# A hybrid attention and HGRN2 layer on eight cores: three bias strips instead of two double buffers, stores issued later, and the inverse deviation from a root and a reciprocal instead of a power

## The diff under test

There are five parts.

- The bias: `strip` keeps the tile of block 1 for three pairs of heads in turn, `bias0` is one buffer for the masked tile of block 0. The strips of pairs 0, 1 and 2 are loaded before the attention, and that of pair 3 as soon as pair 0 has passed. `lowest` waits for its own tile, no more for both of its pair.
- The stores of the prompt's keys and values are issued by GpSimd behind the fourth masking and six of the weights' rests, not behind the second masking. The bias of the cached part comes in four transfers instead of eight.
- The rest of every piece of output weights is made by GpSimd, and none by VectorE. ScalarE rounds the first two pieces one unit earlier.
- The projection of B's half starts with channel group 0 in unit 8, and its banks are dealt anew. The turns of the cached part are moved within the fifth unit.
- The inverse deviation: ScalarE takes the root of the variance, VectorE its reciprocal r, and GpSimd makes one Newton step r(1.5 - 0.5 r r v) of four small operations. ScalarE also takes a root of one column, written to `warm`, ahead of the squares. Before it was one power on GpSimd, (v)^(-0.5).

The reading of keys of dilation 4 in the score product is the same in both kernels.

```diff
@@ -308,9 +308,9 @@
              ("vd", [P, 2, NDENSE // P, P], F32), ("v16", [P, 2, NCLS, P], F32),
-             ("bias", [P, 2, 2, NBLK, UW], F32), ("S0", [P, HB, DB], F32), ("khnS", [P, DB], F32)],
-            [("till_bias", [P, 2 * KD * (XWIDE + OWN) + K4 + 2 * NDENSE + 2 * NCLS * P], F32),
-             ("z", [P, KD, OWN], F32), ("sums", [P, 2, OWN], F32), ("sq", [P, 2, OWN], F32), ("inv", [P, OWN], F32)],
+             ("strip", [P, 3, 2, UW], F32), ("bias0", [P, 2, UW], F32), ("S0", [P, HB, DB], F32), ("khnS", [P, DB], F32)],
+            [("till_bias", [P, 2 * KD * (XWIDE + OWN) + K4 + 2 * NDENSE + 2 * NCLS * P + 2 * UW], F32),
+             ("z", [P, KD, OWN], F32), ("sums", [P, 2, OWN], F32), ("sq", [P, 2, OWN], F32), ("inv", [P, OWN], F32), ("var", [P, OWN], F32), ("step", [P, OWN], F32)],
             [("till_fdv", [P, 2 * KD * (XWIDE + 2 * OWN) + 2 * KD * P], F32), ("expand_r", [P, HALF], F32R)])
@@ -436,9 +437,9 @@
         CBANK = 1
-        zb_banks = (1, 1, 2, 3, 4, 5, 1, 2)
-        za_banks = (6, 7, 3, 4, 5, 1, 2, 6)
-        MEAN, SQUARE = 7, 3
+        zb_banks = (1, 2, 3, 4, 5, 1, 2, 3)
+        za_banks = (6, 7, 4, 5, 1, 2, 3, 6)
+        MEAN, SQUARE = 7, 4
@@ -763,15 +764,12 @@
                     if j == 0:
-                        pe.wait_ge(wo_lo, NG // 2)
-                        pe.wait_ge(wo_lo_odd, NG // 2)
+                        pe.wait_ge(wo_lo, NG)
                         pe.wait_ge(blo_done, NBLK + 1)
...
                     elif j == 1:
-                        pe.wait_ge(zb_kept, 1)
-                    elif j == 2:
                         pe.wait_ge(p_done, NH)
-                    elif j >= 6:
+                    elif j >= 5:
                         pe.wait_ge(zb_kept, j - 4)
@@ -781,8 +779,7 @@
                     if j == 0:
-                        pe.wait_ge(wo_lo, KD // 2)
-                        pe.wait_ge(wo_lo_odd, KD // 2)
+                        pe.wait_ge(wo_lo, KD)
                         pe.wait_ge(alo_done, NP + 1)
@@ -866,28 +863,29 @@
                         cache_scores(1)
-                    if u == 5:
-                        cache_turn(1)
                     if u == 6:
...
                     if u in (8, 9):
-                        project_b(2 * u - 15)
+                        project_b(2 * u - 16)
+                    if u == 5:
+                        cache_turn(0)
                     if u >= 2:
                         values(u - 2)
+                    if u == 5:
+                        cache_turn(1)
                     if 1 <= u <= NP:
...
                         cache_scores(2)
-                    if u == 4:
-                        cache_turn(0)
                     if u == 5:
...
                         cache_outputs()
-                    if u in (7, 8):
-                        project_b(2 * (u - 7))
+                    if u == 8:
+                        project_b(1)
+                project_b(3)
                 for j in range(4, KD):
@@ -1127,7 +1125,12 @@
                         exponential(2 * u)
+                    if u == 5:
+                        cache_turned(0)
+                    if u < NP:
                         exponential(2 * u + 1)
+                    if u == 5:
+                        cache_turned(1)
                     if 1 <= u <= NP:
@@ -1137,24 +1140,25 @@
                         cache_exponential()
-                        cache_turned(0)
                     if u == 5:
-                        cache_turned(1)
                         cache_turned(2)
...
                         round_attention(u - 3)
-                    if u in (4, 5):
-                        round_out_weights(u - 4)
+                    if u in (3, 4):
+                        round_out_weights(u - 3)
                     if u == 7:
...
                 round_attention(NP - 1)
+                nc.scalar.activation(warm[:], lbs[:, 1, 0:1], ACT.Sqrt)
                 for j in range(KD):
...
                 nc.scalar.activation(inv[:], banks[:, MEAN, 0:OWN], ACT.Square).then_inc(st_step, 1)
+                act.wait_ge(st_step, 2)
+                nc.scalar.activation(inv[:], var[:], ACT.Sqrt).then_inc(st_step, 1)
                 for j in range(KD):
@@ -1316,13 +1320,12 @@
                     g, B = divmod(u, NBLK)
-                    if B == 0:
-                        dve.wait_ge(bias_ready, g + 1)
+                    dve.wait_ge(bias_ready, u + 1)
                     if n >= 4:
...
                     nc.vector.tensor_tensor_reduce(prob[:, n % 4], banks[:, 2 + 2 * x:4 + 2 * x].rearrange("p a n -> p (a n)")[:, 0:UW],
-                                                   bias[:, g % 2, x, B], -SCALE, 3e38, ALU.add, ALU.min, low[:, n:n + 1]).then_inc(p_done, 1)
+                                                   strip[:, g % 3, x] if B else bias0[:, x], -SCALE, 3e38, ALU.add, ALU.min, low[:, n:n + 1]).then_inc(p_done, 1)
@@ -1356,15 +1359,10 @@
-                def rest_of_out_weights(n):
-                    k = OUT_ORDER[n]
-                    dve.wait_ge(wo_hi, n + 1)
-                    tt(wout[:, k, 1], raw[:, n % RAW], wout[:, k, 0].bitcast(F32), ALU.subtract).then_inc(wo_lo_odd, 1)
...
                     if part == 0:
-                        dve.wait_ge(cb_landed, 16 * HA)
+                        dve.wait_ge(cb_landed, 16 * NG)
                     by = sbias[:, 0:WIN].rearrange("p (m a r) -> p m a r", a=2, r=NT)
@@ -1429,7 +1427,11 @@
                     dve.wait_ge(st_step, 1)
-                    stt(inv[:], banks[:, SQUARE, 0:OWN], EPS, inv[:], ALU.add, ALU.subtract).then_inc(st_step, 1)
+                    stt(var[:], banks[:, SQUARE, 0:OWN], EPS, inv[:], ALU.add, ALU.subtract).then_inc(st_step, 1)
...
+                def invert_deviation():
+                    dve.wait_ge(st_step, 3)
+                    nc.vector.reciprocal(inv[:], inv[:]).then_inc(st_step, 1)
@@ -1437,8 +1439,7 @@
                     js = slice(2 * n, 2 * n + 2)
-                    if n == 0:
-                        dve.wait_ge(rstd_done, 1)
+                    dve.wait_ge(rstd_done, 4)
                     dve.wait_ge(zc_done, n + 1)
@@ -1515,8 +1516,6 @@
                         rest_of_attention(u - 3)
-                    if 5 <= u <= 8:
-                        rest_of_out_weights(2 * u - 9)
                     if u == 2:
@@ -1538,6 +1537,8 @@
                     centre(n)
+                    if n == 0:
+                        invert_deviation()
                 for n in range(KD // 2):
@@ -1583,16 +1584,14 @@
-                    u = g % 2
-                    pool.wait_ge(bias_landed[u], 16 * 12 * (g // 2 + 1))
-                    if g < 2:
-                        pool.wait_ge(never_set, 2)
-                    one, two = bias[:, u, :, 0], bias[:, u, :, 1]
+                    two = strip[:, g % 3]
                     wide = lambda c0, n: kmask[:, c0:c0 + n].unsqueeze(1).to_broadcast([P, 2, n])
-                    ptt(one[:, :, 0:K1], two[:, :, 0:K1], wide(0, K1), ALU.add)
-                    ptt(one[:, :, C16:C16 + K16 - 16], two[:, :, C16 + 16:C16 + K16], wide(C16, K16 - 16), ALU.add)
-                    ptt(one[:, :, C4:C4 + K4 - 64], two[:, :, C4 + 64:C4 + K4], wide(C4, K4 - 64), ALU.add).then_inc(bias_moved, 1)
-                    pool.wait_ge(bias_moved, g + 1)
+                    pool.wait_ge(strip_landed[g % 3], 16 * 12 * (g // 3 + 1))
+                    pool.wait_ge(p_done, 4 * g - 2) if g else pool.wait_ge(never_set, 2)
+                    ptt(bias0[:, :, 0:K1], two[:, :, 0:K1], wide(0, K1), ALU.add)
+                    ptt(bias0[:, :, C16:C16 + K16 - 16], two[:, :, C16 + 16:C16 + K16], wide(C16, K16 - 16), ALU.add)
+                    ptt(bias0[:, :, C4:C4 + K4 - 64], two[:, :, C4 + 64:C4 + K4], wide(C4, K4 - 64), ALU.add).then_inc(bias_ready, 1)
+                    pool.wait_ge(bias_ready, 2 * g + 1)
                     ptt(two[:, :, C16:C16 + 96], two[:, :, C16:C16 + 96], wide(C16, 96), ALU.add)
@@ -1670,7 +1669,7 @@
                 for c0, c1 in ((C16 + K16 - 16, C16 + K16), (C4 + K4 - 64, C4 + K4)):
-                    nc.gpsimd.memset(bias[:, :, :, 0, c0:c1], NEG).then_inc(never_set, 1)
+                    nc.gpsimd.memset(bias0[:, :, c0:c1], NEG).then_inc(never_set, 1)
                 pool.wait_ge(mask_landed, 16)
@@ -1684,11 +1683,16 @@
                     pool.wait_ge(cq_done, x + 1)
-                for h in range(HA):
-                    r = 32 * (h // 2) + NT * (h % 2)
-                    src = bass.AP(tensor=rep_s.tensor, offset=h * LD + NT - 1, ap=[[HA * LD - 1, NT], [1, WIN + NT]])
-                    pool.dma_start(sbias[r:r + NT, :], src).then_inc(cb_landed, 16)
+                for g in range(NG):
+                    src = bass.AP(tensor=rep_s.tensor, offset=2 * g * LD + NT - 1, ap=[[LD, 2], [HA * LD - 1, NT], [1, WIN + NT]])
+                    pool.dma_start(sbias[32 * g:32 * g + 2 * NT, :], src).then_inc(cb_landed, 16)
                 mask_bias(1)
```

(59 more changed lines are left out.)

## What the kernel has to compute

```python
# D_MODEL 1024, SEQ 2048, 8 sample sequences of 8 tokens, 8 heads x 64 (A), 4 heads x 128 (B)
h = x @ w_in                        # q, k, v, gate of A; q, f, i, gate of B
# A: for (window, dil) in ((128, 1), (512, 4), (2048, 16)): keys at distances 0, dil, ..., window
s = einsum('...qhd,...khd->...hqk', q, k) * SCALE + bias    # bias by T5 bucket of the distance
s = where(mask, s, -inf)
p = exp(s - max(s)); out = (p / sum(p)) @ v; lse = max(s) + log(sum(p))
attn = sum(softmax(lses) * outs)    # the three windows merged by their denominators
# B: S_t = diag(f_t) S_{t-1} + (1 - f_t) i_t^T,  o_t = S_t^T q_t, RMSNorm of each head
mix = concatenate([attn * silu(ga), o_n * silu(gb)])
z = ALPHA * x + mix @ w_out
mu = mean(z); var = mean((z - mu) ** 2)
y = (z - mu) * rsqrt(var + 1e-5) * ln_g + ln_b
# outputs: y, the window of keys and values of prompt and samples, the HGRN2 states
```

## The kernel as it stood

| | |
|---|---|
| median of 3 runs | 588.35 us (586.28 to 588.67) |
| profiled execution, its own time | 591.63 us |
| span of its slowest core (core 4) | 589.8 us |
| spans of the eight cores | 577.0 to 589.8 us |
| granted TensorE clock, mean of core 4 | 0.941 of full speed |
| busy: PE, DVE, ACT, POOL | 500.6, 225.6, 170.5, 140.1 us |
| chain that ended last: PE, POOL | 68%, 9% |

### One profiled run, no edit

How to read it: one execution, slowest core, us unless ns; L and a number is a source line. 1 busy time by engine, 2 the same in 40 slices (tenths; PEclk the granted TensorE clock), 3 DMA queues, 4 the chain that set the end, 5 groups by cost and what they waited for, 6 DMA issues and landing times.

```text
span 589.8 us, 9889 instructions; the slowest of 8 cores (577.0 to 589.8 us)
## 1 busy us (share of the span) xinstructions
PE 500.6 (85%) x4198; PEld 434.7 (74%) x4198; DVE 225.6 (38%) x427; ACT 170.5 (29%) x338; POOL 140.1 (24%) x130
## 2 busy tenths in 40 slices
PE   3988999999999999999998999999989497894000
PEld 3977998988989898979878898879745265794000
DVE  3655534253615322256745231200174256355001
ACT  3652413222323132364111231323252355111002
POOL 1043220000031111100100000021880343103994
PEclk9999999999999999999998999999999699699555
DMA  7772752221276656555102020338895436100002
GB/s 192 221 224 89 173 126 78 63 75 42 56 165 172 155 140 178 146 185 196 39 37 82 19 91 2 96 132 281 229 203 139 143 93 203 36 2 0 0 0 73
DMA packets 37631, 67.49 MB, mean 114 GB/s; under 512 B 6502, under 2 KB 21622, under 8 KB 37204
## 3 DMA queue, kind: packets, MB, share of 16 engines
q1 hardware_dynamic: 30836, 52.27, 30.0%
q0 software_dynamic: 5648, 14.44, 10.8%
q10 hardware_dynamic: 1104, 0.15, 0.2%
HBM read 61.82 MB, written 15.11 MB: 130 GB/s over the span
## 4 chain that ended last, share of the span: by engine, by line
PE 68%; POOL 9%; issue 6%; DVE 4%; DMA 4%; ACT 4%; SPq 3%; ACTq 1%; DVEq 0%; POOLq 0%
PE banks L466 29%; PE banks L477 26%; POOL inv L1706 7%; SPq L1723 3%; PE banks L533 2%; PE banks L554 1%; DMA bias<-bias_rep 1%; DMA raw<-in_w_f 1%; DMA raw<-in_w_o 1%; POOL W L1559 1%; PE banks L522 1%; DVE prob L1324 1%; ACT wout L1037 1%; PE banks L656 1%; PE banks L647 1%
## 5 line engine op out<-in xcount | busy, mean ns | idle before, releaser
L466 PE MATMUL banks<-X,W 128*128 128x256 f32 (+2 forms) x1248 | 159.6, 288 | 10.7 <-DVE W L1170 10.7
L466 PEld LDWEIGHTS banks<-X,W 128*128 128x128 f32 x1248 | 155.9, 192 | 12.1 <-DVE W L1170 10.9
L477 PE MATMUL banks<-W,X 128*128 128x512 f32 (+1 forms) x648 | 155.9, 397 | 4.0 <-POOL W L1559 4.0
L477 PEld LDWEIGHTS banks<-W,X 128*128 128x128 f32 (+1 forms) x648 | 118.7, 186 | 33.7 <-POOL W L1559 5.3
L1170 DVE TENSOR_TENSOR X<-raw,X 128x512 fp32r<-128x512 f32 (+2 forms) x45 | 30.8, 704 | 118.3 <-ACT X L906 118.3
L466 PE MATMUL banks<-Xo,Wo 128*128 128x264 f32 x384 | 49.6, 285 | 0.0
L466 PEld LDWEIGHTS banks<-Xo,Wo 128*128 128x128 f32 x384 | 48.1, 188 | 1.7 <-issue 1.0
L1706 POOL TENSOR_TENSOR inv<-inv,half 128x264 f32<-128x264 f32 x1 | 42.5, 42493 | 23.2 <-DVE inv L1432 23.2
L1170 DVE TENSOR_TENSOR Wo<-raw,Wo 128x1024 fp32r<-128x1024 f32 x15 | 19.7, 1311 | 45.3 <-ACT Wo L906 45.3
L906 ACT ACTIVATE X<-raw 128x512 fp32r<-128x512 f32 (+2 forms) x45 | 27.5, 636 | 15.5 <-DMA raw<-in_x_kv 15.5
L940 ACT ACTIVATE fdv<-banks 128x512 f32<-128x512 f32 x16 | 9.5, 596 | 72.5 <-PE banks L477 72.5
(11 more groups left out here) (240 smaller groups left out, 645.0 us busy)
## 6 DMA issues: line engine op xcount, KB each, us to landing
raw<-in_w_o SPq DMA_DIRECT2D x15, 512.0 KB, 4.7
raw<-in_x_win SPq DMA_DIRECT2D x21, 256.0 KB, 3.4
raw<-in_x_kv SPq DMA_DIRECT2D x16, 256.0 KB, 3.2
raw<-in_w_out SPq DMA_DIRECT2D x8, 512.0 KB, 4.5
out_vwin_s<-in_cache_v POOLq DMA_DIRECT2D x8, 510.0 KB, 13.6
vrow<-vst POOLq DMA_DIRECT2D x10, 256.0 KB, 2.4
raw<-in_w_f SPq DMA_DIRECT2D x4, 512.0 KB, 6.2
out_kwin_s<-in_cache_kT POOLq DMA_DIRECT2D x8, 256.0 KB, 7.0
```

Source lines behind the costliest of these rows:

```text
L466: mm = pe.matmul(out, w[wp][:, k], X[:, xp, k, c0:c0 + n], start=(k == 0 and m == 0), stop=(k == KD - 1 and m == 2))
L477: mm = pe.matmul(out, X[:, xp, k, c0:c0 + m], rows_of(wp, k), start=(k == 0 and n == 0), stop=(k == KD - 1 and n == 2))
```

## Expected

The prediction took one GpSimd power on the path to bound the end, and TensorE and its handovers to bound the attention. It summed 588 - 37 - 6 = 545 us, range 537 to 555.

## Timing with the edit

Change in run time: -8.9%.

| | before | after |
|---|---|---|
| median | 588.51 us (4 runs, 586.28 to 589.27) | 536.34 us (4 runs, 533.0 to 537.9) |
| ratio | | 0.9112, 95% interval 0.9058 to 0.9165 |
| spans of the eight cores | 577.0 to 589.8 us | 527.8 to 533.4 us |

The kernel became 52.2 us faster, 0.7 us beyond the fast end of the stated range. One execution with the strips late (589.2 us) and one of the kernel before (630.0 us) among those timed for the experiments had one die at a granted clock of 0.81 to 0.85, and the ratios are taken without them. The page of the kernel after shows a busier TensorE and less of the chain on GpSimd (before: PE 68%, POOL 9%, clock 0.941 on the slowest core; after: PE 79%, POOL 2%, clock 0.982).

The account below looks back on a forecast made before the run.

Parts of the forecast that it names:

- main term: End of the run: replacing the 42.49 us GpSimd power with a chain of about 5.5 us saves some 37 us.
- net 6: Attention and projection: TensorE waits removed, less delays from GpSimd's weight work and the longer bias load; net gain 6 us.
- chain of 5.5 us: End of the run: ScalarE root, VectorE reciprocal and four small GpSimd operations replace the power, about 5.5 us.
- up to 2 us allowed for the reciprocal: End of the run: VectorE reciprocal allowed up to 2 us, where rows have VectorE at 0.43 us for this shape.
- 3.2 us for four small GpSimd operations: End of the run: four GpSimd operations at about 0.8 us each with the handover, 3.2 us.
- two waits that it named: TensorE idles 6.81 us at 465 us after late third-pair strips, and 4.81 us at 503.69 us behind VectorE's output-weight halves.
- feared that GpSimd, making all eight rests of the weights, would hold up the last projections: GpSimd does eight halves at about 2.4 us in a row, stores between; may delay last projections by some us.
- VectorE's rests alone: TensorE's 4.81 us idle at 503.69 us lies behind a VectorE queue doing halves of output weights; these move to GpSimd.
- a strip loaded ahead takes the wait away: Attention: third strip loaded ahead removes TensorE's 6.81 us idle at 465 us, after GpSimd had waited 18.08 us for strips.
- the stores stop competing: Attention: stores moved behind stop competing for the DMA engines; no separate size given.
- named this loss: Attention: the longer bias load delays the first values; no separate size given, counted within the net 6 us.

## Afterwards

### Why the prediction was right in its main term and missed its range

The prediction put the gain at 43 us, 37 for the end and a net 6 for the attention and the projection, and gave 545 us with 537 to 555 as its range. Measured were 52.2 us and 536.34 us.

**The main cause, forecast and shown: the power on GpSimd.** One GpSimd power on 128x264 took 42.49 us, with only 2.5 us of VectorE's centring beside it. The prediction put a chain of 5.5 us in its place; it took 5.6 us from the spread of the variance to the first normalising, where it had been 43.1 us. With this chain put into the kernel before, and nothing else, the ratio was 0.9386, which is 36.1 us of 588.5, or 69% of the whole gain. The pieces were well sized too: up to 2 us allowed for the reciprocal (1.79 us measured), 3.2 us for four small GpSimd operations (from 523.07 to 525.87 us, 2.8 us). The reciprocal took four times what a two-input VectorE operation on 128x264 took. The Trainium skill, VectorE: DVE Perf Modes, section Walkthrough: the 8-slice pipeline in each mode, says that a reciprocal runs as an iterated hardware division with a repeat count of 8; the trace agrees that it is the slow one, with 1.79 us against 0.43 us.

**The step that failed: the net 6 us of the attention and the projection.** This term measured 52.2 - 36.1 = 16 us by the ratios, and 14.3 us by the start of the last sum over the channels on TensorE, which ends this part (532.1 to 517.8 us, median of the eight cores). The two waits that it named did go, but their size and that of the losses were wrong. In what follows a unit is one pair of heads on one block of 128 queries, numbered 0 to 7, and a step is the time from the first score matmul of one unit to that of the next, as the median of the cores.

- It named two idle times of TensorE, 6.81 us and 4.81 us, as what would go. These are 11.6 us, so its net 6 us leave 5.6 us for losses. Instead, the steps from unit 4 to 5 and from 5 to 6 became 7.9 and 1.6 us shorter, and the stretch from the scores of unit 7 to the projection of A's half 6.8 us, 16.3 us in all, and the one loss was 2.8 us in the step from unit 2 to 3. With each wait the granted clock was at half for some 10 us (0.50 from about 462 to 472 us and from about 503 to 513 us on the slowest core), so the work behind it was slow as well: the first score matmuls of a unit took 1.65 us there and 0.92 us at full clock. The Trainium skill, TensorE: Matmul & The Clock Gate, section What's actually happening, says that a gate passes the full 2.4 GHz or half of it by how busy the engine has been; the rows agree, as the clock fell while TensorE stood idle.
- It did not see the second wait in TensorE's queue. The turn of the cached part's probabilities stood ahead of unit 5's scores and waited for an exponential that ScalarE made behind both of unit 4, which the late strip delayed. With only the cached part's turns put back into the kernel after, the step from unit 4 to 5 took 9.1 us instead of 6.6 us.
- It feared that GpSimd, making all eight rests of the weights, would hold up the last projections. It did not: TensorE ran from B's projection into A's without a wait. With half of the rests back on VectorE and the order and banks of the projection of B's half as before, the kernel took a ratio of 0.9263 instead of 0.9112, 8.9 us of 588.5. With the rests alone back on VectorE, the stretch from unit 7 to the projection of A's half took 28.3 us, between 33.1 us (both back) and 26.1 us (the kernel after). So the new order and banks are worth 4.8 us while VectorE makes rests: channel group 1 no longer shares a bank with group 0, and no longer waits until VectorE has kept that one. The prediction had named VectorE's rests alone. They are worth 2.2 us once the banks are dealt anew; what they are worth with the old banks was not run. In the kernel before, up to 3.7 of the 4.81 us lay behind one such rest, by an estimate: TensorE fell idle at 498.88 us, and VectorE was waiting for that rest or making it until 502.59 us.

**The third strip was credited wrongly, and this is the lesson of the case.** The prediction said that a strip loaded ahead takes the wait away, and that the stores stop competing. Each of the two alone takes the wait away: the step from unit 4 to unit 5 is 6.6 us with the strip loaded ahead and the stores early, and 6.6 us with the strip late and the stores late. With the strip late and the stores early it is 11.0 us. Here "ahead" means that the strip is loaded ahead of the attention, and "late" that it is loaded only when the first pair of heads has passed; in the late runs the fourth strip comes later too. As ratios:

| | stores early | stores late |
|---|---|---|
| strips late | 0.9181 (0.9152 to 0.9209) | 0.9037 (0.9007 to 0.9067) |
| third strip ahead | 0.9108 (0.9084 to 0.9131) | 0.9112 (0.9058 to 0.9165), the kernel after |

Moving the stores is worth 8.5 us (1.44% of 588.5) where the strip is late, and nothing where it is ahead. The third strip is worth 4.3 us where the stores are early, and where they are late it costs 4.4 us. The upper left kernel was timed on another chip than the two it is compared with, each against the kernel before on its own chip. The intervals of the right column overlap at their ends, so the cost is best taken against the kernel with stores early and the strip ahead, on the same chip: 535.19 against 531.01 us, with intervals that do not meet; this takes it that the place of the stores is worth nothing there, as the lower row shows within its intervals. Twelve more transfers ahead of the first values push these back, and the step from unit 2 to unit 3 takes 11.7 us instead of 9.0 us in the median, or some 14 us on the four cores whose TensorE then waits 2.3 to 4.3 us for values and some 9 us on the others. The prediction named this loss, but did not ask if the strip was still needed once the stores were gone. That the transfers collide is shown by the DMA share of a core: 0.97 from 436 to 442 us with the stores there, 0.56 without, and GpSimd can begin on the landed strip at 455.2 us instead of 447.4 us in the median of the cores. GpSimd issues the stores and SyncE the strips, on different queues. The Trainium skill, Trainium Kernel Development and Optimization, section Key Constraints, says that transfers of all queues run on the same 16 DMA engines and interleave; the runs agree.

**What stays open.** The cached part's turns put back alone cost 5 us by the ratios and about 3 us by the steps; the intervals do not settle which. How the gain behind unit 7 divides between the rests and the order with the banks is open in one direction, as said above. The finer waits for each unit's bias, the single buffer for block 0 and the four transfers in place of eight for the cached bias were not tried by themselves. With these three as after, the weights' rests on GpSimd, and strips, stores and turns as before, the step from unit 4 to 5 was 14.7 us (before: 14.5 us), so they gave nothing there that shows.

### What to carry to other kernels

A wait has to be sized by the time between the same points of two neighbouring units, once with the wait and once without it, and not by the engine's idle time in one row: the half clock behind it and the next waits in the same queue come on top (16.3 us here, where the two idle times were 11.6 us). When two parts of a change can each take away the same wait, they are not added; one of them may be pure cost, and a two by two of runs shows it. A single slow elementwise operation at the end of a kernel, where nothing overlaps it, is worth a count of its columns times the cost seen in a smaller one. Here that gives 264 times 0.21 us, or 55 us as an estimate, where 42.49 us were measured.

### What the runs showed of the hardware that was not expected

- GpSimd's power grew with the columns and cost much more than its other operations: 42.49 us for 128x264 against 0.74 us for a multiplication of that shape, a factor of 57. A smaller one of the kernel before, 128x8, already told it: 1.68 us, which is 0.21 us a column, and 42.49 / 264 = 0.16 us.
- Loading ScalarE's function for the root took 1.28 us. In the timeline of core 1 after it fell under TensorE's projection, and the root behind the squares then took 0.42 us with no second load.

```profile
498.95 1.28 ACT L1155 ACT_TABLE_LOAD   x1
500.25 0.20 ACT L1155 ACTIVATE warm<-lbs 128x1 f32<-128x1 f32 x1
```
